# Shifting weight loads and cache conversions between the prompt-head and sample stages of a hand-ordered attention kernel

## Chip, cores and metric

One core of a Trainium2 chip. The metric is the device time of one execution in microseconds (us), lower is better.

## What is computed

One inference step of a two-layer encoder. Layer A is gated linear attention, layer B is latent attention (MLA). There are 512 prompt rows and 8 running streams ("samples") of 16 rows, each with a cache of 512 latent rows (256 wide) and 512 rotary rows (64 wide). The change touches layer B only. Cut to that:

```python
def mla_attend(q, k, v, q_offset):      # per block of queries
    s = einsum('bqhd,bshd->bhqs', qi, k) * scale
    s = where(k_chunk <= q_chunk, s, -inf)
    p = softmax(s)
    return einsum('bhqs,bshd->bqhd', p, v)

# layer B
q = rmsnorm(q_lat, q_norm) @ w_uq               # 8 heads x (128 + 64)
k = [ckv @ w_uk , krope]; v = ckv @ w_uv        # ckv: cache + new rows
o = mla_attend(q, k, v) * silu(gate)
x = x + rmsnorm(o @ w_out, norm_post)
```

For the samples, w_uk is folded into the query and w_uv is applied after attention, so that scores and context are computed directly against the cached latent rows.

## The kernel before

Every product is done as three matmuls of split operands (`mm3`, L1348 to L1352): a tensor x is kept as `hi` (a copy made by ScalarE, L840) and `lo` = x - hi (made by VectorE, L1066, or by GpSimd for two tensors of the samples). So every weight or cache tile that comes from DRAM goes through the same stations: a DMA into one of four buffers `stage` of 128x1024 f32, a `hi` copy on ScalarE (ACT), a `lo` subtraction on VectorE (DVE) or GpSimd (POOL), and only then can TensorE (PE) use it.

The order of the work is one list written by hand: `steps()` (L111) returns STEPS, a list of tuples. Each engine walks the whole list and does its part of each step, strictly in the order of the list (PARTS at L278 says which engines take part). An engine's part of a step waits for the part of the engine before it in that tuple, and for what `after(...)` names. So the place of a step in the list is its place in the queue of every engine that has a part in it.

The steps that matter here:

- `("piece", name, j)`: half a weight slab. DMA, ACT `slab_hi`, DVE `slab_lo` (L1095). `("wo","B",0)` is the first quarter of layer B's output weight, used by the steps `y0`. `"uv"` is w_uv for the samples, used by `so`.
- `("ct", b)`: the transposed latent cache of stream b. ACT writes `sT_hi` (L1011), DVE `sT_lo` (L1304). `("cr", b)`: its rotary rows. ACT writes `skS` (L1023), POOL `skL` (L820). `("cs", b)`: the latent cache again, rows on partitions. ACT writes `cn_hi` (L1032), POOL `cn_lo` (L816). All three have two sets of buffers, by b % 2.
- `("ss", b)`: the scores of stream b. PE waits for DVE's `ct b` and POOL's `cr b` (L1586 and L1587), does 17 matmuls, DVE takes the row maximum (L1327), ACT the exponential (L1035).
- `("st", b)`: PE transposes the probabilities (L1605), ACT copies `spT_hi`, DVE makes `spT_lo`.
- `("sv", b)`: PE multiplies them with `cn` (L1612), DVE scales into `ctxn` (L1335). `("cx", b)`: PE transposes `ctxn` (L1616), ACT and DVE write `qab`.
- `("y0", t)`: a 128x256 tile of the output projection for prompt rows. `("so",)`: the samples' context times w_uv, after `cx 7`.
- In `prompt_heads` (L229), for each of 8 heads: `T` transposes the probabilities of head h (DVE writes `pT_lo`), `S`/`N` are scores and softmax of head h+1, `qn`/`kh`/`qabs` the projections of head h+2, `O`/`Oh` the output of head h.

Staged loads are numbered in the order of the list (STAGED, L311). Load n goes to `stage[n % 4]`. SyncE (SP) issues load n + 4 when it comes to step n in the list and the last engine has read load n (L705, L656).

PE writes into four PSUM banks in turn. A step on PE waits until the step four places earlier among the PE steps has been read (`before_bank`, L608).

Before the change a stream's `ct` and `cr` stand in the list a whole iteration ahead of its `ss`: in iteration b of `samples` (L254) the list is `st b, ct b+3, cr b+3, cs b+1, ss b+2, cx b-1, sv b`.

Of the kernel before, what the change touches and what calls it, by code (L numbers as in the profile page):

```python
# [10 lines left out]
SB, SL = 8, 16  # L11
# [190 lines left out]
def latent_layer(out, load):  # L202
    out += [("lcn",)]
    load("kq")
    out += [("qa",), ("qas",)]
    load(("gb", 3))
    out += [("kq",), ("kqs",), ("cn",), ("och",), ("qs",)]
    load(("gb", 2))
    out += [("gb", 3, 0), ("cT", 0), ("cT", 1), ("gb", 3, 1), ("cT", 2), ("cT", 3), ("cT", 4)]
    load("uqr")  # L210
    out += [("gb", 2, 0)] + [("qT", t) for t in range(NT)] + [("gb", 2, 1)]
    load(("gb", 1))
    out += [("qr", 0), ("qr", 1), ("qr", 2), ("qrT", 0), ("gb", 1, 0), ("qrT", 1), ("qr", 3), ("qrT", 2), ("qr", 4)]
    load(("gb", 0))
    out += [("gb", 1, 1), ("qrT", 3)]
    load(("uvn", 0))
    load(("uvn", 1))
    out += [("gb", 0, 0), ("qrT", 4), ("gb", 0, 1)]
    load(("hd", 0))
    load(("hd", 1))  # L220
    out += [("vh", 0, t) for t in range(NP)] + [("vh", 1, 0), ("vh", 1, 1)]
    load(("hd", 2))
    out += [("qn", 0), ("kh", 0), ("vh", 1, 2), ("vh", 1, 3), ("qabs", 0)]
    load(("hd", 3))
    prompt_heads(out, load)
    samples(out, load)


def prompt_heads(out, load):  # L229

    for h in range(-1, HB):
        if h >= 0:
            out += [("T", h, 0), ("T", h, 1)]
        if h + 1 < HB:
            out += [("S", h + 1, 0), ("S", h + 1, 1), ("N", h + 1, 0), ("N", h + 1, 1)]
        else:
            out += [("ct", 2), ("cr", 2), ("ss", 1)]
        if h + 2 < HB:
            out += [("qn", h + 2), ("kh", h + 2)]
        if h >= 0:  # L240
            out += [("O", h), ("Oh", h)]
        if h + 2 < HB:
            out += [("qabs", h + 2)]
        if 0 <= h < 4:
            load(("hd", h + 4))
        elif h == 4:
            out += [("piece", ("wo", "B", 0), 0)]
        elif h == 5:
            out += [("ct", 0), ("cr", 0)]
        elif h == 6:  # L250
            out += [("ct", 1), ("cr", 1), ("ss", 0), ("cs", 0)]


def samples(out, load):  # L254

    for b in range(SB):
        out += [("st", b)]
        if b + 3 < SB:
            out += [("ct", b + 3), ("cr", b + 3)]
        if b + 1 < SB:  # L260
            out += [("cs", b + 1)]
        if b + 2 < SB:
            out += [("ss", b + 2)]
        if b:
            out += [("cx", b - 1)]
        if b == 4:
            out += [("piece", ("wo", "B", 0), 1)]
        if b in (5, 6):
            out += [("y0", b - 5), ("piece", "uv", b - 5)]
        if b == SB - 1:  # L270
            load(("wo", "B", 1))
            out += [("y0", 2)]
        out += [("sv", b)]
    out += [("ldk",), ("y0", 3), ("cx", SB - 1)]
# [1407 lines left out]
```

How the kernel before makes its waits and increments, by code:

```python
        def after(eng, who, *step):  # L604
            eng.wait_ge(done[who], AT[who][step])
# [43 lines left out]
        @block.sync  # L650
# [51 lines left out]
                    continue  # L702
                kind = step[0]
                if step in STAGED_NO:
                    n = STAGED_NO[step] + NSTAGE
                    if n < len(STAGED):
                        load_stage(n)
                elif kind == "lds":
                    h = step[1]
                    if h:
                        sp.wait_ge(state_out, 16 * h)
                    else:
                        after(sp, "pe", "c", NT - 1)
# [13 lines left out]
                    sp.dma_start(x1[:, 0:NP, :], dram["x_prompt"][0].rearrange("(t p) d -> p t d", p=P)).then_inc(rest_in, 16)  # L729
                    sp.dma_start(x1[:, NP, :], dram["x_sample"].rearrange("b l d -> (b l) d")).then_inc(rest_in, 16)
                elif kind == "keep":
                    t = step[1]
                    after(sp, "dve", "r", "A", t)
                    sp.dma_start(kept[:, t, :], x1[:, t, :]).then_inc(kept_out, 16)
                elif kind == "ldk":
                    after(sp, "pe", "sv", SB - 1)
                    sp.wait_ge(kept_out, 16 * NT)
                    sp.dma_start(xB[:, :, :], kept).then_inc(rest_in, 16)
                elif kind == "och":
                    after(sp, "dve", "lcn")
# [11 lines left out]
                                 xB[:, t, :]).then_inc(y_out, 16)  # L754
            sp.wait_ge(y_out, 16 * NT)
            sp.wait_ge(latent_out, 16 * 4)
            sp.wait_ge(state_out, 16 * HA)
```

## Time and profile before

| what | value |
|---|---|
| median of 3 runs | 715.56 us (714.65 to 722.47) |
| the profiled execution, its own time | 714.65 us |
| its span, first to last instruction | 712.9 us |
| PE busy | 644.5 us (90%) |
| DVE busy | 417.7 us (59%) |
| ACT busy | 291.9 us (41%) |
| POOL busy | 177.8 us (25%) |
| TensorE clock granted, mean | 0.955 of full |

The profiled execution's own time is 1.75 us more than its span; that part lies around the instructions. Times in rows are counted from the start of the span. The prompt heads end at about 594 us, the samples run from there to about 650 us, and the rest is the output projection. In a row of a timeline the first number is the start and the second the length, in us. A bracket at the end of a row gives how long that engine stood idle before it, and what released it.

### The profile page before, as it was taken

Reading aid. Unit: us, or ns where it says so; the run is one execution under the profiler, and the core shown is the slowest. Engines: PE = TensorE matmul, PEld = TensorE weight load, DVE = VectorE, ACT = ScalarE, POOL = GpSimd, SP = SyncE. Lnnn points to the kernel's source line nnn. Section 1 sums busy time; section 2 is a strip of 40 time slices with the busy share of each in tenths; the row PEclk is TensorE's granted clock in tenths of the full one; section 3 lists DMA queues with packets and bytes.
Section 4 is the critical chain, followed back from the end, with each engine's and each line's share of the span. In section 5 each row is a group of like instructions: output and inputs, shape, how many; then the busy total and the mean of one; then the engine's idle time right before and its main releaser. Section 6 shows DMA issues by size and latency. Waiting matters only on the chain.

```text
span 712.9 us, 12204 instructions
## 1 busy us (share of the span) xinstructions
PE 644.5 (90%) x4778; PEld 614.2 (86%) x4778; DVE 417.7 (59%) x608; ACT 291.9 (41%) x550; POOL 177.8 (25%) x172
## 2 busy tenths in 40 slices
PE   2696987999999988999789999999999979979995
PEld 1666985999999978999789989998899968879995
DVE  4525237755756676533767676656788876652325
ACT  5346413414324232432443342345556557851311
POOL 4500203502503505221534440021000016730004
PEclk9788898999999998999999999999999999997998
DMA  9300312622612716123323331123010125756003
GB/s 293 121 1 5 116 60 66 177 61 68 196 49 69 220 32 249 61 60 101 152 60 89 92 119 60 44 63 103 1 60 16 45 77 189 226 194 231 1 2 147
DMA packets 66538, 70.83 MB, mean 99 GB/s; under 512 B 8993, under 2 KB 60449, under 8 KB 66354
## 3 DMA queue, kind: packets, MB, share of 16 engines
q1 hardware_dynamic: 66482, 70.06, 31.0%
q8 instruction: 38, 0.62, 0.3%
q14 instruction: 18, 0.15, 0.1%
HBM read 59.27 MB, written 10.78 MB: 98 GB/s over the span
## 4 chain that ended last, share of the span: by engine, by line
PE 63%; DVE 17%; ACT 10%; issue 4%; POOL 2%; DMA 2%; SPq 0%; DVEq 0%; ACTq 0%; POOLq 0%
PE bank L1350 20%; PE bank L1351 19%; PE bank L1352 19%; DVE slab_lo L1066 4%; ACT slab_hi L840 2%; ACT prob L999 2%; DVE pT_lo L1066 1%; PE bank L1392 1%; DVE rows L1266 1%; DVE rows L1062 1%; ACT qS L840 1%; DVE hat_lo L1066 1%; DMA stage<-in_cache_ckv_dram 1%; PE bank L1529 1%; POOL stat L774 1%
## 5 line engine op out<-in xcount | busy, mean ns | idle before, releaser
L1350 PE MATMUL bank<-slab_hi,hat_hi 128*128 128x256 f32 (+1 forms) x600 | 172.6, 288 | 10.9 <-DVE hat_lo L1066 5.8
L1351 PE MATMUL bank<-slab_lo,hat_hi 128*128 128x256 f32 (+1 forms) x600 | 170.8, 285 | 0.0
L1352 PE MATMUL bank<-slab_hi,hat_lo 128*128 128x256 f32 (+1 forms) x600 | 170.7, 284 | 0.0
L1350 PEld LDWEIGHTS bank<-slab_hi,hat_hi 128*128 128x128 f32 x600 | 117.2, 195 | 13.2 <-DVE hat_lo L1066 6.2
L1351 PEld LDWEIGHTS bank<-slab_lo,hat_hi 128*128 128x128 f32 x600 | 117.8, 196 | 0.0
L1352 PEld LDWEIGHTS bank<-slab_hi,hat_lo 128*128 128x128 f32 x600 | 117.2, 195 | 0.0
L1066 DVE TENSOR_TENSOR slab_lo<-stage,slab_hi 128x1024 fp32r<-128x1024 f32 (+3 forms) x69 | 86.0, 1247 | 15.3 <-ACT slab_hi L840 13.4
L1350 PE MATMUL bank<-hat_hi,slab_hi 128*128 128x320 f32 (+1 forms) x272 | 85.6, 315 | 1.0 <-DVE slab_lo L1066 0.6
L1351 PE MATMUL bank<-hat_lo,slab_hi 128*128 128x320 f32 (+1 forms) x272 | 84.8, 312 | 0.0
L1352 PE MATMUL bank<-hat_hi,slab_lo 128*128 128x320 f32 (+1 forms) x272 | 84.7, 311 | 0.0
L840 ACT ACTIVATE slab_hi<-stage 128x1024 fp32r<-128x1024 f32 (+3 forms) x69 | 70.7, 1025 | 29.3 <-issue 14.5
L792 POOL TENSOR_TENSOR stage<-stage,gain_a_norm_pre 128x1024 f32<-128x1024 f32 (+1 forms) x25 | 46.9, 1875 | 39.8 <-DMA stage<-in_a_w_in_dram 38.0
L1350 PEld LDWEIGHTS bank<-hat_hi,slab_hi 128*128 128x128 f32 (+1 forms) x272 | 50.5, 186 | 2.4 <-ACT slab_hi L840 0.7
L1351 PEld LDWEIGHTS bank<-hat_lo,slab_hi 128*128 128x128 f32 (+1 forms) x272 | 50.6, 186 | 0.8
L1352 PEld LDWEIGHTS bank<-hat_hi,slab_lo 128*128 128x128 f32 (+1 forms) x272 | 50.5, 186 | 0.8
L1352 PE MATMUL bank<-slab_hi,oT_lo 128*128 128x256 f32 x160 | 45.3, 283 | 0.0
L802 POOL TENSOR_SCALAR stat<-stat 128x1 f32<-128x1 f32 (+1 forms) x8 | 2.5, 306 | 144.6 <-ACT junk L939 128.4
L820 POOL TENSOR_TENSOR skL<-stage,skS 128x512 fp32r<-128x512 f32 x8 | 13.8, 1726 | 93.5 <-ACT skS L840 93.5
L1350 PE MATMUL bank<-slab_hi,qS 128*128 128x256 f32 x128 | 36.8, 288 | 0.0
L1351 PE MATMUL bank<-slab_lo,qS 128*128 128x256 f32 x128 | 36.5, 285 | 0.0
L1392 PE MATMUL bank<-const,rows 128*128 128x128 f32 x120 | 17.7, 304 | 18.0 <-DVE rows L1103 15.3
L1392 PEld LDWEIGHTS bank<-const,rows 128*128 128x128 f32 x120 | 15.4, 158 | 18.7 <-DVE rows L1103 15.5
(311 smaller groups left out, 1509.0 us busy)
## 6 DMA issues: line engine op xcount, KB each, us to landing
stage<-in_a_w_in_dram SPq DMA_DIRECT2D x24, 512.0 KB, 4.7
stage<-in_b_w_in_dram SPq DMA_DIRECT2D x10, 512.0 KB, 4.2
st_s<-in_state_gla_dram SPq DMA_DIRECT2D x4, 1024.0 KB, 6.5
out_dram<-st_s SPq DMA_DIRECT2D x4, 1024.0 KB, 5.2
stage<-in_a_w_out_dram SPq DMA_DIRECT2D x8, 512.0 KB, 4.5
stage<-in_b_w_out_dram SPq DMA_DIRECT2D x8, 512.0 KB, 3.4
stage<-in_ckvT_dram SPq DMA_DIRECT2D x8, 512.0 KB, 4.2
stage<-in_cache_ckv_dram SPq DMA_DIRECT2D x8, 512.0 KB, 4.2
```

Of the source, the lines that this page charges most:

```text
L774: return pool.tensor_tensor(r, r, minus_half[:, 0:count], ALU.pow)
L792: last = pool.tensor_tensor(spot(n, i), spot(n, i), over(gain[g][:, k0:k1], cols), MUL)
L820: last = pool.tensor_tensor(skL[b][:, :], staged_as(kind, step), raw(skS[b][:, :]), SUB)
L840: return act.activation(out, in_, ACT.Copy)
L999: last = act.activation(prob[u][:, c0:c0 + i + 1, :], bank[:, j, 0:(i + 1) * P].rearrange("p (s n) -> p s n", n=P), ACT.Exp, bias=S1(("S", ...
L1062: return dve.tensor_tensor(out, a, b, op)
L1066: return dve.tensor_tensor(lo, full, raw(hi), SUB)
L1266: last = dve.tensor_scalar(qln[:, t, :], qln[:, t, :], S1(("qa",), stat2, t), None, MUL)
L1350: pe.matmul(out, a[0], b[0], start=first, stop=False)
L1351: pe.matmul(out, a[0], b[1], start=False, stop=False)
L1352: return pe.matmul(out, a[1], b[0], start=False, stop=last)
L1392: last = pe.transpose(row[:, k * P:(k + 1) * P], rows[:, t, k * P:(k + 1) * P], ident)
```

## The change

Both pieces of `wo B 0` and both pieces of `uv` are loaded and converted in `prompt_heads` (after heads 4 and 5) instead of one piece there and three in `samples`. `ct 0` moves one head earlier, `cs 0` one head earlier. `ct 2` and `cr 2` leave the end of `prompt_heads`. In `samples`, iteration b now converts `ct b+2` and `cr b+2` and then does `ss b+2` at once, and `cs b+1` follows behind it.

```diff
         else:
-            out += [("ct", 2), ("cr", 2), ("ss", 1)]
+            out += [("ss", 1)]
...
         elif h == 4:
-            out += [("piece", ("wo", "B", 0), 0)]
+            load(("wo", "B", 0))
+            out += [("ct", 0)]
         elif h == 5:
-            out += [("ct", 0), ("cr", 0)]
+            out += [("cr", 0), ("cs", 0)]
+            load("uv")
         elif h == 6:
-            out += [("ct", 1), ("cr", 1), ("ss", 0), ("cs", 0)]
+            out += [("ct", 1), ("cr", 1), ("ss", 0)]
...
     for b in range(SB):
         out += [("st", b)]
-        if b + 3 < SB:
-            out += [("ct", b + 3), ("cr", b + 3)]
+        if b + 2 < SB:
+            out += [("ct", b + 2), ("cr", b + 2), ("ss", b + 2)]
         if b + 1 < SB:
             out += [("cs", b + 1)]
-        if b + 2 < SB:
-            out += [("ss", b + 2)]
         if b:
             out += [("cx", b - 1)]
-        if b == 4:
-            out += [("piece", ("wo", "B", 0), 1)]
         if b in (5, 6):
-            out += [("y0", b - 5), ("piece", "uv", b - 5)]
+            out += [("y0", b - 5)]
```

`load(name)` appends all pieces of a slab.

## Rows read from the trace of the kernel before

**Rows 1.** The page: shares of the chain that ended last, by engine

```profile
PE 63%; DVE 17%; ACT 10%; issue 4%; POOL 2%; DMA 2%; SPq 0%; DVEq 0%; ACTq 0%; POOLq 0%
```

**Rows 2.** Busy time by stretch: us, then each engine's busy us, clock, DMA

```profile
587.00:591.00 4.00, 3.93 (x13) 3.24 (x13) 1.51 (x2) 3.87 (x6) 2.24 (x1) 0.57 0.58 189
600.00:620.00 20.00, 19.32 (x133) 17.28 (x132) 12.90 (x20) 16.62 (x26) 14.38 (x7) 1.00 0.74 230
...
652.20:662.50 10.30, 10.30 (x50) 10.30 (x50) 2.31 (x2) 2.18 (x3) 0.00 (x0) 0.50 0.28 118
```

**Rows 3.** What PE waited for, 560 to 713 us: total, times, longest

```profile
PE bank L1616 <- DVE ctxn L1335: 3.6, 3, 1.5
PE bank L1350 <- POOL skL L820: 3.6, 2, 3.4
```

**Rows 4.** Timeline of DVE in the heads 3 to 6

```profile
547.91 0.69 DVE L1062 TENSOR_TENSOR rows<-bank,rows 128x512 f32<-128x512 f32 x1
...
559.55 0.69 DVE L1062 TENSOR_TENSOR rows<-bank,rows 128x512 f32<-128x512 f32 x1
...
562.57 1.23 DVE L1066 TENSOR_TENSOR slab_lo<-stage,slab_hi 128x1024 fp32r<-128x1024 f32 x1 [0.36 <-ACT slab_hi L840]
...
571.43 0.69 DVE L1062 TENSOR_TENSOR rows<-bank,rows 128x512 f32<-128x512 f32 x1
...
575.85 1.69 DVE L1066 TENSOR_TENSOR pT_lo<-bank,pT_hi 128x640 fp32r<-128x640 f32 x2 [0.17 <-ACT pT_hi L840]
```

**Rows 5.** Timeline of ACT, the conversions behind head 5

```profile
573.29 1.06 ACT L840 ACTIVATE sT_hi<-stage 128x1024 fp32r<-128x1024 f32 x1
574.38 0.63 ACT L840 ACTIVATE skS<-stage 128x512 fp32r<-128x512 f32 x1
```

**Rows 6.** Timeline of POOL and DVE around 380 us, and POOL's cn_lo

```profile
376.64 5.29 POOL L792 TENSOR_TENSOR stage<-stage,gain_b_norm_pre 128x512 f32<-128x512 f32 x3
...
380.21 3.52 DVE L1066 TENSOR_TENSOR slab_lo<-stage,slab_hi 128x768 fp32r<-128x768 f32 x2
...
588.76 2.39 POOL L816 TENSOR_TENSOR cn_lo<-stage,cn_hi 128x1024 fp32r<-128x1024 f32 x1 [1.95 <-ACT cn_hi L840]
```

**Rows 7.** Groups of DVE by shape: count, busy us, mean ns

```profile
L1066 DVE TENSOR_TENSOR st_lo<-st_in,st_hi 128x768 fp32r<-128x768 f32 x4 | 3.8, 958 | 3.2 <-ACT st_hi L840 3.1
```

**Rows 8.** Timeline of PE, samples: starts of ss, cx, st, O

```profile
587.07 0.47 PE L1350 MATMUL bank<-sT_hi,qab_hi 128*128 128x512 f32 x1 [3.39 <-POOL skL L820]
...
591.51 0.44 PE L1350 MATMUL bank<-pT_hi,vN 128*128 128x512 f32 x1
...
593.94 0.48 PE L1350 MATMUL bank<-sT_hi,qab_hi 128*128 128x512 f32 x1
...
599.72 0.47 PE L1350 MATMUL bank<-sT_hi,qab_hi 128*128 128x512 f32 x1 [0.22 <-POOL skL L820]
...
602.59 0.40 PE L1616 MATMUL bank<-const,ctxn 128*128 128x128 f32 x2
...
604.61 0.71 PE L1605 MATMUL bank<-const,sprob 128*128 128x128 f32 x5
...
622.88 0.50 PE L1350 MATMUL bank<-sT_hi,qab_hi 128*128 128x512 f32 x1
```

**Rows 9.** Timeline of ACT and DVE in the samples, in order of time

```profile
595.19 0.71 ACT L840 ACTIVATE spT_hi<-bank 128x640 fp32r<-128x640 f32 x1
...
598.35 0.82 DVE L1327 TENSOR_REDUCE stat<-bank 128x1 f32<-128x640 f32 x1
...
599.27 0.79 ACT L1035 ACTIVATE sprob<-bank,stat 128x640 f32<-128x640 f32 x1 [0.52 <-DVE stat L1327]
...
603.49 1.06 ACT L840 ACTIVATE cn_hi<-stage 128x1024 fp32r<-128x1024 f32 x1 [0.84 <-DMA stage<-in_cache_ckv_dram]
604.58 0.80 ACT L1035 ACTIVATE sprob<-bank,stat 128x640 f32<-128x640 f32 x1
...
605.50 0.38 ACT L840 ACTIVATE qab_hi<-bank 128x256 fp32r<-128x256 f32 x1
605.91 0.71 ACT L840 ACTIVATE spT_hi<-bank 128x640 fp32r<-128x640 f32 x1
```

## The prediction

> **What bounds the kernel now.** I read the page first. The chain that ended last is 63% PE, 17% DVE and 10% ACT [rows 1], so PE is the main limit, but not everywhere. The stretches of the change say more. Among the samples, from 600 to 620 us, PE is busy 19.32 of 20 us at full clock while ACT has 16.62, DVE 12.90 and POOL 14.38 [rows 2]. PE is the bound there, and the three others convert the next streams beside it. The list of waits shows what is left to win in that stage: PE waits three times for `ctxn`, 3.6 us in all, and 3.4 us once for `skL` [rows 3]. In the prompt heads it is the other way round. One head takes 11.64 us (547.91 to 559.55) and the next, whose weight piece is 128 columns wider on both ACT and DVE, 11.88 us (559.55 to 571.43) [rows 4]. A period that follows so small an addition to ACT and DVE is set by their chain: whatever is added to DVE there is paid.
>
> **Part 1: the pieces and `ct 0` in heads 4 and 5.** Behind head 4 DVE gets two more subtractions of 1024 columns (`wo B 0` piece 1, `ct 0`). Each takes 1.23 us plus 0.03 of gap [rows 4]. ACT's copies of 1.06 [rows 5] run ahead of them. Cost 2.5 us. It could be 0 if some wait of DVE took it in, but the 0.24 us above speaks against that.
>
> Behind head 5 the list held `ct 0, cr 0` and now holds `cr 0, cs 0, uv 0, uv 1`. ACT began there at 573.29 and DVE's `pT_lo` of the next head at 575.85 [rows 4, 5]. Now, on the same clock: skS 0.67, cn_hi 1.09, then the first `slab_hi`, whose DVE half can start when its 1.06 us and 0.1 of gap are over, so at 576.2. Two `slab_lo` of 1.26 bring `pT_lo` to 578.7. That is 2.9 us later. Beside this POOL has `skL` and then `cn_lo` of 2.39 us [rows 6], which starts near 575.2 and ends near 577.6, 1.4 us after `slab_lo` could start. The trace shows how such a pair meets: at 380.21 two `slab_lo` of 768 columns took 3.52 us while POOL worked on SBUF operands until 381.93 [rows 6], where four subtractions of the same width took 0.958 us each [rows 7]. The excess of 1.6 us is nearly the overlap of 1.7 us. So I add 1.4 us. Bounds: 0 and 1.9 us.
>
> The Trainium skill says the same as a rule (SBUF — State Buffer, section "Who interferes with whom"): a DVE instruction with two SBUF inputs and a GpSimd instruction that reads SBUF exclude each other, and the later one waits for the whole of the first. It goes further than the row. By it `sT_lo` would wait for `cn_lo`, and `skL` for `sT_lo`, in every iteration of Part 3, about 0.2 us each time, and the total would be 1 us more.
>
> The waits of PE of 2.5 and 4.3 us that these additions open in the heads may also cost it its full clock. At low clock a 4 us stretch like the one behind the wait at 587.07 loses about 1.6 us (Part 3). I take 0 for it and keep up to 3 us more for the range.
>
> **Part 2: the pieces that leave the samples.** Each stood on ACT and DVE in front of a `ctxn`, for which PE waited 0.6, 1.5 and 1.5 us [rows 3]. Without them DVE needs some 0.2 us more than PE has cover for, each time. Gain 3.6 - 0.6 = 3.0 us. Bounds: 2 and 3.6. Their DMAs move with them: SP now issues four more loads behind heads 4 and 5 and three fewer from iteration 4 on, each still four loads ahead of its use. A load there had a head's 11.9 us for its way, so I count it at nothing; were it late, the wait would stand on ACT ahead of `uv`, inside the 3 us kept above.
>
> **Part 3: `ct b+2, cr b+2` straight ahead of `ss b+2`.** This decides. PE's queue is now `st b, ss b+2, cx b-1, sv b`. ACT takes `ct b+2` only after `spT_hi` of `st b`, and that needs PE's transposes of `st b`. So nothing of PE's own stands between them: PE ends `st b` and waits until ACT has made spT_hi, sT_hi and skS and POOL skL. `cx b-1` and `sv b` are ready, but stand behind `ss b+2`. The trace has this very chain, with its cover: ACT starts `spT_hi` of stream 0 at 595.19 [rows 9] and PE starts the `ss` that needed the `skL` behind it at 599.72, released by `skL` [rows 8]. That is 4.53 us. There it was the `ss` of one iteration later, and PE waited 0.22 us.
>
> First `ss` (stream 2): it began at 593.94 and will now begin when that chain ends, at 599.72, since `ct 2` takes the place that `ct 3` had. +5.8 us.
>
> Then the period from one `ss` to the next. There is a second effect: `cs b+1` now stands behind `ss b+2` on ACT, so the chain passes through the exponential too. Link by link:
>
> - `ss` on PE. At full clock 2.87 us (599.72 to 602.59). After the one wait of 3.39 us it took 4.44 us (587.07 to 591.51) [rows 8], with a granted clock of 0.57 over 587 to 591 [rows 2], that is the 1.2 GHz level for most of it. The waits to come are longer than 3.39 us, so I take 4.44.
> - from there to DVE's maximum about 0.3 (the last matmul's length), maximum to exponential 0.92 (598.35 to 599.27), exponential to the next on ACT 0.92 (604.58 to 605.50) [rows 9].
> - `cn_hi` 1.09 (603.49 to 604.58), `qab_hi` 0.41 (605.50 to 605.91) [rows 9].
> - then spT_hi to the next `ss`, 4.53.
>
> Sum 12.6 us, or 11.0 at full clock. PE's `st` of the next stream starts only 4.9 us after its `ss` (599.72 to 604.61) and 6.5 at the low start, in time for ACT. Before, five periods took 622.88 - 593.94 = 28.94 us. Now 5 x 12.6 - 0.4 (no `cx` in iteration 0) = 62.6 us: +33.7. The seventh stream's own `ss` at low clock adds 4.44 - 2.87 = 1.6 us behind that. DMA does not get late: each load still has four loads' distance, over periods twice as long.
>
> What stays: the wait of 3.4 us ahead of `ss 1` [rows 3]. It comes from O 6, Oh 6, `ct 1`, `cr 1`, and their order is unchanged. `ct 2` and `cr 2` leaving from there frees ACT and DVE while PE is the later one. Worth 0.
>
> **Sum.** 2.5 + 2.9 + 1.4 + 5.8 + 33.7 + 1.6 - 3.0 = 44.9 us. Onto the profiled execution's 714.65 us that is 759.6, say 760 us. The median of the runs is 0.9 us above the profiled one, too little to matter.
>
> The clock at the end is left as it is: from 652.2 to 662.5 PE ran at 0.50 though it was busy throughout [rows 2], 5.15 us lost. With the `ctxn` waits gone this drop may not come. Bounds 0 and -5.2; I take 0, since the last gap ahead of it (`cx 7` to `so`) stays.
>
> **Rivals.**
>
> A. Full clock in spite of the waits. For it: the drop does not follow from a wait's length alone, as 652.2 shows. Against: the longest wait in this stage did bring it. Period 11.0, so 5.8 + 25.8 in place of 5.8 + 33.7, and no 1.6: 750 us, and 745 if the drop at 652 goes too. Chance 0.11.
>
> B. The low clock persists. PE works 4.9 of 11 us or less, and at 652.2 low clock lasted 10.3 us under full load. Then `ss` takes 5.7 us, and `st` starts 9.8 us after `ss`. PE becomes the later one: 9.8, some 1.4 for transposes at half speed, 4.53, period 15.7 us. 5 periods give +49.2, last `ss` +2.9: 776 us. Chance 0.11.
>
> C. The wait does not arise, because ACT gets to `ct b+2` before PE needs it. ACT would have to run ahead of PE's `st b`, which its queue forbids. Then only the heads and the pieces count: 714.65 + 6.8 - 3.0 = 718.5 us. Chance 0.03.
>
> D. Faster. As C, and the pieces in the heads are hidden too, and PE, which no longer stops at `cx`, keeps its clock at 652.2: 714.65 - 3.0 - 5.15 = 706.5 us. It decides from the point where PE's wait ahead of each of the six `ss` is under (8.15 - 0)/6 = 1.4 us; the chain above is some 5. Chance 0.02.
>
> **How the numbers follow.** Forecast 760 us with 0.73. The 8-in-10 range takes in the bounds of the forecast (heads +3, end -5, `ss` wholly at low clock +1.2 a period) and most of A and B: 747 to 777 us. About 1% (7 us) is what a measurement can tell from no change. Slower by more than that: forecast, A and B, 0.95. Same: C, 0.03. Faster: D, 0.02.
>
> **What would show it.** Right: PE idle ahead of `ss` by some 5 to 6 us, six times, released by POOL's `skL`, about 33 us in the list of waits where 3.6 stood; starts of `ss` 12 to 13 us apart; in the samples a mean clock clearly under 1; the head behind head 4 later by 2.5 us and the one behind head 5 by 4.3 us more; no wait over 0.5 us for `ctxn`. Wrong: `ss` still 6 us apart, or PE released by a DMA there, which would put the cost on the ring of stage buffers.

## The result and the profile after

The median after the change is 767.21 us (766.32 to 770.14, 4 runs); beside it the kernel before took 715.92 us. The ratio is 1.0704, with a 95% interval of 1.0633 to 1.0776: slower by 7%. The profiled execution took 768.09 us, with a span of 766.3 us and a mean granted clock of 0.921, so 53.4 us more than the profiled execution of before. The forecast was 760 us. All stretches below come from the two profiled executions. Some executions of a kernel run in a slower state and every ratio leaves these out, so a ratio need not be the quotient of the two medians beside it.

The page of after shows that the chain that ended last has moved a little towards POOL and PE [rows 1]:

```profile
PE 67%; DVE 13%; ACT 11%; issue 4%; POOL 3%; DMA 1%; SPq 0%; DVEq 0%; ACTq 0%; POOLq 0%
```

That view hides the event: an idle PE is not named in it, and low clock counts as PE's work. The list of what PE waited for, 540 to 767 us (total us, times, longest), has it. It answers to [rows 3]:

```profile
PE bank L1348 <- POOL skL L818: 35.3, 7, 5.6
PE bank L1348 <- DVE pT_lo L1064: 8.4, 2, 5.6
PE bank L1348 <- DVE qab_lo L1064: 1.5, 1, 1.5
PE bank L1614 <- DVE ctxn L1333: 0.8, 2, 0.4
```

Where 3.6 us stood for `skL`, there are now seven waits of 35.3 us together. The `ctxn` waits fell from 3.6 to 0.8 us. The two waits for `pT_lo` in the heads were short before (0.22 and 1.28 us) and now take 8.4 us. No DMA is in the list. The row of before for them, 560 to 713 us:

```profile
PE bank L1350 <- DVE pT_lo L1066: 1.5, 2, 1.3
```

The timeline of PE of after gives the places: a row of head 6's scores and one of `O 6`, then the starts of `ss 1`, `ss 2`, `ss 3`, `ss 4` and `ss 7`, and the first matmul of `so`. It answers to [rows 8]:

```profile
567.11 0.64 PE L1348 MATMUL bank<-qlT_hi,slab_hi 128*128 128x320 f32 x1 [2.76 <-DVE pT_lo L1064]
...
586.92 0.77 PE L1348 MATMUL bank<-pT_hi,vN 128*128 128x512 f32 x1 [5.61 <-DVE pT_lo L1064]
...
596.35 0.47 PE L1348 MATMUL bank<-sT_hi,qab_hi 128*128 128x512 f32 x1 [1.91 <-POOL skL L818]
...
608.99 0.77 PE L1348 MATMUL bank<-sT_hi,qab_hi 128*128 128x512 f32 x1 [5.50 <-POOL skL L818]
...
622.31 0.77 PE L1348 MATMUL bank<-sT_hi,qab_hi 128*128 128x512 f32 x1 [5.55 <-POOL skL L818]
...
635.99 0.76 PE L1348 MATMUL bank<-sT_hi,qab_hi 128*128 128x512 f32 x1 [5.58 <-POOL skL L818]
...
677.00 0.77 PE L1348 MATMUL bank<-sT_hi,qab_hi 128*128 128x512 f32 x1 [5.58 <-POOL skL L818]
...
703.71 0.30 PE L1348 MATMUL bank<-qab_hi,slab_hi 128*128 128x128 f32 x1 [1.47 <-DVE qab_lo L1064]
```

Below, `O h` stands for the start of the first of these rows of DVE for head h, and `ss b` and `so` for the start of the step on PE. The outputs of the heads 4 to 7 and the pair of subtractions behind head 5 stand in the timeline of DVE of after, beside [rows 4]:

```profile
559.42 0.69 DVE L1060 TENSOR_TENSOR rows<-bank,rows 128x512 f32<-128x512 f32 x1
...
576.11 0.69 DVE L1060 TENSOR_TENSOR rows<-bank,rows 128x512 f32<-128x512 f32 x1 [0.53 <-PE bank L1350]
...
581.17 3.94 DVE L1064 TENSOR_TENSOR slab_lo<-stage,slab_hi 128x1024 fp32r<-128x1024 f32 x2 [2.12 <-ACT slab_hi L838]
...
591.14 0.69 DVE L1060 TENSOR_TENSOR rows<-bank,rows 128x512 f32<-128x512 f32 x1
...
603.05 0.69 DVE L1060 TENSOR_TENSOR rows<-bank,rows 128x512 f32<-128x512 f32 x1 [1.14 <-PE bank L1350]
```

Three more places of before bound the same stretches, from its timelines of DVE (`O 6`, `O 7`) and PE (`so`):

```profile
581.86 0.69 DVE L1062 TENSOR_TENSOR rows<-bank,rows 128x512 f32<-128x512 f32 x1
...
593.74 0.69 DVE L1062 TENSOR_TENSOR rows<-bank,rows 128x512 f32<-128x512 f32 x1 [0.38 <-PE bank L1352]
...
650.21 0.30 PE L1350 MATMUL bank<-qab_hi,slab_hi 128*128 128x128 f32 x1 [1.47 <-DVE qab_lo L1066]
```

With these rows and [rows 4, 8] the 53.4 us can be laid out without a remainder, beside the terms of the prediction:

| stretch | before, us | after, us | difference | predicted |
|---|---|---|---|---|
| start to `O 4` | 559.55 | 559.42 | -0.1 | 0 |
| `O 4` to `O 5` | 11.88 | 16.69 | +4.8 | +2.5 |
| `O 5` to `O 6` | 10.43 | 15.03 | +4.6 | +2.9 +1.4 |
| `O 6` to `O 7` | 11.88 | 11.91 | 0.0 | 0 |
| `O 7` to `ss 2` | 0.20 | 5.94 | +5.7 | +5.8 |
| `ss 2` to `ss 7` | 28.94 | 68.01 | +39.1 | +33.7 |
| `ss 7` to `so` | 27.33 | 26.71 | -0.6 | +1.6 -3.0 |
| `so` to the end | 62.69 | 62.59 | -0.1 | 0 |
| sum | 712.9 | 766.3 | +53.4 | +44.9 |

Three quarters of the loss lie between `ss 2` and `ss 7`. The table of stretches of after shows what state PE was in (us, then busy us of PE, PEld, DVE, ACT, POOL, granted clock, DMA share, GB/s):

```profile
567.00:573.00 6.00, 5.89 (x21) 5.70 (x22) 4.35 (x12) 2.88 (x9) 0.00 (x0) 0.50 0.46 173
...
649.67:655.01 5.34, 5.34 (x17) 4.57 (x18) 0.00 (x0) 0.00 (x0) 0.00 (x0) 0.50 0.46 154
655.01:663.30 8.29, 2.75 (x24) 2.51 (x23) 3.95 (x6) 4.72 (x7) 4.21 (x2) 0.91 0.19 60
```

Rows two and three are one period: `ss 5` alone, all of it at the 1.2 GHz level and with ACT, DVE and POOL idle; then `cx`, `sv` and `st` in 2.75 us, and 5.6 us in which PE waits while the three others work. PE and the other engines take turns.

The period before that one, link by link, from the timelines of DVE, ACT and POOL of after in order of time, beside [rows 9]:

```profile
641.62 0.82 DVE L1325 TENSOR_REDUCE stat<-bank 128x1 f32<-128x640 f32 x1 [7.01 <-PE bank L1598]
642.54 0.79 ACT L1033 ACTIVATE sprob<-bank,stat 128x640 f32<-128x640 f32 x1 [8.80 <-DVE stat L1325]
643.46 1.06 ACT L838 ACTIVATE cn_hi<-stage 128x1024 fp32r<-128x1024 f32 x1
644.55 0.38 ACT L838 ACTIVATE qab_hi<-bank 128x256 fp32r<-128x256 f32 x1
644.96 0.70 ACT L838 ACTIVATE spT_hi<-bank 128x640 fp32r<-128x640 f32 x1
645.70 1.06 ACT L838 ACTIVATE sT_hi<-stage 128x1024 fp32r<-128x1024 f32 x1
646.79 0.63 ACT L838 ACTIVATE skS<-stage 128x512 fp32r<-128x512 f32 x1
647.07 1.23 DVE L1064 TENSOR_TENSOR sT_lo<-stage,sT_hi 128x1024 fp32r<-128x1024 f32 x1
647.56 1.85 POOL L818 TENSOR_TENSOR skL<-stage,skS 128x512 fp32r<-128x512 f32 x1 [0.55 <-ACT skS L838]
```

`ss 4` began at 635.99. To the maximum 5.63 us, to the exponential 0.92, to `cn_hi` 0.92, to `qab_hi` 1.09, to `spT_hi` 0.41, and from there to the next `ss` at 649.67 4.71: 13.68 us. The links are the ones that the prediction listed (sum 12.6). The first is 0.9 us longer, the last 0.2 us, and the starts of `ss` from 608.99 on are 13.32, 13.68, 13.68, 13.67 and 13.66 us apart.

### The profile page after: what moved, and what is told of

Same layout as the page of the kernel before. It is cut to its first block, busy times and chain, and to the rows that moved or that the text cites. A ratio compares the mean times of both kernels' runs of the same rounds, so it can differ in the third digit from the quotient of the medians.

```text
span 766.3 us, 12204 instructions
## 1 busy us (share of the span) xinstructions
PE 662.1 (86%) x4778; PEld 629.3 (82%) x4778; DVE 418.6 (55%) x608; ACT 291.8 (38%) x550; POOL 177.9 (23%) x172
## 4 chain that ended last, share of the span: by engine, by line
PE 67%; DVE 13%; ACT 11%; issue 4%; POOL 3%; DMA 1%; SPq 0%; DVEq 0%; ACTq 0%; POOLq 0%
PE bank L1348 21%; PE bank L1349 20%; PE bank L1350 20%; DVE slab_lo L1064 3%; POOL skL L818 2%; ACT slab_hi L838 1%; ACT prob L997 1%; DVE pT_lo L1064 1%; PE bank L1390 1%; ACT sT_hi L838 1%; ACT cn_hi L838 1%; DVE rows L1060 1%; ACT qS L838 1%; ACT skS L838 1%; DVE hat_lo L1064 1%
## 5 line engine op out<-in xcount | busy, mean ns | idle before, releaser
L1348 PE MATMUL bank<-sT_hi,qab_hi 128*128 128x512 f32 x16 | 10.3, 641 | 35.3 <-POOL skL L818 35.3
L1348 PEld LDWEIGHTS bank<-sT_hi,qab_hi 128*128 128x128 f32 x16 | 4.6, 284 | 37.4 <-issue 34.6
```

The lines of the kernel that those rows point to most:

```text
L1348: pe.matmul(out, a[0], b[0], start=first, stop=False)
```

## The experiments

Two theories went in. T1, the prediction's: the whole loss comes from the place of `ct` and `cr` right ahead of `ss`, with PE's low clock as a multiplier, and the pieces in the heads cost 7 to 9 us. Rivals: the loss comes from the pieces and loads that moved; or the clock alone makes the period. For stretches I use `O 4` to `so` (90.66 us before, 144.29 after), because two places that no edit touches differ from one execution to the next: the start of `O 4` lies between 559.4 and 566.5 us in these profiles, and `so` to the end takes either 62.3 to 62.8 or 57.7 to 57.9 us.

**1. The look-ahead back, the pieces left in the heads.** Edit on the kernel after:

```diff
-            out += [("ss", 1)]
+            out += [("ct", 2), ("cr", 2), ("ss", 1)]
...
-        if b + 2 < SB:
-            out += [("ct", b + 2), ("cr", b + 2), ("ss", b + 2)]
+        if b + 3 < SB:
+            out += [("ct", b + 3), ("cr", b + 3)]
         if b + 1 < SB:
             out += [("cs", b + 1)]
+        if b + 2 < SB:
+            out += [("ss", b + 2)]
```

> The changed kernel with ct and cr again one iteration ahead of their ss (ct b+3, cr b+3, cs b+1, ss b+2; ct 2 and cr 2 back ahead of ss 1); the weight pieces stay in the heads. Theory 1 (the conversions exposed ahead of ss are the loss): PE's waits on skL ahead of ss 2 to ss 7 vanish, starts of ss about 5.8 us apart, what stays is the heads' 9.4 us less 3.0 us of ctxn waits: about 722 us. Theory 2 (the loss comes from the earlier weight loads, which crowd the heads and shift the ring of stage buffers): above 750 us.

722.38 us (717.86 to 725.62, 10 runs), ratio to before 1.007 (1.0034 to 1.0105). The list of PE's waits of this kernel from 540 us on:

```profile
PE bank L1350 <- DVE pT_lo L1066: 8.6, 2, 5.9
PE bank L1350 <- DVE qab_lo L1066: 1.5, 1, 1.5
PE bank L1350 <- POOL skL L820: 1.1, 2, 0.9
PE bank L1616 <- DVE ctxn L1335: 0.8, 2, 0.4
```

The `skL` waits are gone, the `pT_lo` waits remain. `ss` starts 5.62 to 5.97 us apart. So putting the order in `samples` back takes away 45 of the 51 us between the medians, and 6 stay. In the profile `O 4` to `so` is 93.39 us, only 2.7 over before, though `O 4` to `O 6` is 29.43 instead of 22.31: behind `O 6` 1.3 us come back, and these are clock: `ss 1` starts 5.2 us after `O 6` in both kernels, but here it ran at full clock (1.00 over 598.19 to 602.6, where before had 0.62 over 587.07 to 591.51). And the samples themselves are 3.1 us shorter without the pieces. The profiled execution has another 4.0 us ahead of `O 4` (563.54 to 559.55), so the 6 us are not all the pieces' doing.

**2. The order alone.** Edit on the kernel before: only the block in `samples` and the `ct 2, cr 2` ahead of `ss 1` as in the change; pieces, `ct 0` and `cs 0` stay where they were.

```diff
-            out += [("ct", 2), ("cr", 2), ("ss", 1)]
+            out += [("ss", 1)]
...
-        if b + 3 < SB:
-            out += [("ct", b + 3), ("cr", b + 3)]
+        if b + 2 < SB:
+            out += [("ct", b + 2), ("cr", b + 2), ("ss", b + 2)]
         if b + 1 < SB:
             out += [("cs", b + 1)]
-        if b + 2 < SB:
-            out += [("ss", b + 2)]
```

> The kernel before with only the order inside the samples changed (ct b+2, cr b+2, ss b+2, cs b+1; ct 2 and cr 2 gone from the end of the heads); the pieces stay where they were. Theory 1: the heads unchanged, the samples as in the changed kernel, so 716 + 5.7 + 39.1 + about 2.5 = 763 us, with six waits of 5 to 6 us on skL. Theory 2: within 3 us of 716.

766.85 us (761.47 to 767.37, 4 runs), ratio 1.0645 (1.0577 to 1.0712). The heads are as before (`O 4` at 559.56). PE's timeline has `ss` at 599.64, 612.70, 626.20, 639.77, 653.39 and 668.45, and one thing that was not expected: the last period is 15.06 us.

```profile
653.39 0.76 PE L1348 MATMUL bank<-sT_hi,qab_hi 128*128 128x512 f32 x1 [5.58 <-POOL skL L818]
...
668.45 0.76 PE L1348 MATMUL bank<-sT_hi,qab_hi 128*128 128x512 f32 x1 [7.00 <-DVE sT_lo L1064]
```

The piece of `wo` in iteration 4 stands on ACT and DVE ahead of `ct 7`. In the new order they are on the chain: the period is 1.4 us longer than the one before it. The `ctxn` waits of the other pieces, 3.6 us, are there as well.

By the medians the two parts are more than the whole: this kernel loses 50.7 us and experiment 1 loses 6.2, the whole change 51.3. The pieces do not explain that. Without them the stretch from `O 7` to `so` is 3.1 us shorter in the old order (53.41 to 56.47) and 2.9 us shorter in the new (100.66 to 103.60), so the change gets the same saving as experiment 1. From `O 4` to `so` this kernel loses 47.1 us (137.74), experiment 1 2.7 and the whole change 53.6. Of the 3.8 us left there 3.7 are low clock in the heads, which the profile of after has and that of experiment 1 has not: 2.3 us from `O 4` to `O 5` and 1.4 us from `O 6` to `O 7`. What sets the medians apart lies outside the stretch or in executions without a profile, and stays open. The profiled execution of this kernel took 761.47 us, over 5 us less than the other three.

**3. The clock taken out.** 24 matmuls of 128x512 on a constant, into the bank that `ss` overwrites, stand ahead of the waits of `ss 2` to `ss 7`. They do nothing but keep PE busy. Edit on the kernel after:

```diff
                 elif kind == "ss":
                     b = step[1]
+                    for _ in range(24 if b > 1 else 0):
+                        pe.matmul(bank[:, 0, :], const_r[:, 0:P], const_r[:, 0:512], start=True, stop=True)
                     after(pe, "dve", "ct", b)
```

> The changed kernel with 24 matmuls of 128x512 without use ahead of the waits of each ss from stream 2 on (written into the bank that ss then overwrites), so that TensorE is busy while it would wait. Theory 1 with the clock as a part of its own (2.5 us in each period of 13.7): ss at full clock takes 2.9 us and not 5.3, the period falls to about 11.2 us, five periods save 12 us and the last ss 2.5 us: about 753 us. If the waits alone make up the loss and the clock is without effect on the chain: 767 us or more, since the filler adds work.

747.66 us (745.45 to 756.41, 4 runs), ratio 1.0418 (1.0332 to 1.0504): 20 us less than after, for work that is thrown away. The table of stretches for 648 to 663 us, first of this kernel:

```profile
648.00:663.00 15.00, 14.99 (x81) 12.45 (x80) 5.46 (x8) 5.38 (x9) 6.50 (x4) 1.00 0.40 130
```

and then of after:

```profile
648.00:663.00 15.00, 8.09 (x39) 7.10 (x39) 4.25 (x7) 4.72 (x7) 5.54 (x3) 0.73 0.33 113
```

The periods are 10.92 to 11.09 us, against 11.0 in the prediction's sum at full clock. At 650.70 `skL` ended, at 650.80 `ss` began. So PE was kept busy for just as long as the chain needed. Of the excess of a period over the old 5.8, some 5.2 us are the exposed chain and 2.6 us the clock.

**4. `cr` ahead of `ct`.** If `skL` is the last link, and `sT_lo` holds POOL up, the other order should shorten the chain. Edit on the kernel after:

```diff
-            out += [("ct", b + 2), ("cr", b + 2), ("ss", b + 2)]
+            out += [("cr", b + 2), ("ct", b + 2), ("ss", b + 2)]
```

> The changed kernel with cr b+2 ahead of ct b+2 in the samples. In the changed kernel skL on POOL starts 0.5 to 0.8 us into sT_lo and takes 1.64 to 2.06 us, and PE waits for it. Theory 1 with skL held up by DVE's sT_lo: with skS first, skL (about 1.15 us by itself) runs beside ACT's sT_hi, and the chain ends with sT_lo, 4.1 us after spT_hi begins and not 4.5 to 4.7: six times 0.6 us less, about 764 us; PE's waits then end on DVE sT_lo and the length of skL is 1.2 us. If skL is 1.65 us long by itself: skL is off the chain all the same, but its length stays 1.65 us and over.

769.56 us (766.05 to 772.67, 4 runs), ratio 1.0698 (1.0627 to 1.0769): no gain. The operation did get shorter, as the groups of POOL by shape show (count, busy us, mean ns); first this kernel:

```profile
L818 POOL TENSOR_TENSOR skL<-stage,skS 128x512 fp32r<-128x512 f32 x8 | 10.5, 1316 | 97.0 <-ACT skS L838 96.8
```

and then after:

```profile
L818 POOL TENSOR_TENSOR skL<-stage,skS 128x512 fp32r<-128x512 f32 x8 | 14.0, 1756 | 104.0 <-ACT skS L838 103.8
```

The hold-up changed sides. `skS` was ready at 658.05, but `skL` stands behind `cn_lo` in POOL's queue and began only at 658.81. It then ran first, and DVE's `sT_lo`, usually 1.23 us, took longer, in the timelines of POOL and DVE of this kernel:

```profile
656.38 2.36 POOL L814 TENSOR_TENSOR cn_lo<-stage,cn_hi 128x1024 fp32r<-128x1024 f32 x1 [9.88 <-ACT cn_hi L838]
658.81 1.27 POOL L818 TENSOR_TENSOR skL<-stage,skS 128x512 fp32r<-128x512 f32 x1
...
659.24 1.92 DVE L1064 TENSOR_TENSOR sT_lo<-stage,sT_hi 128x1024 fp32r<-128x1024 f32 x1 [0.48 <-ACT sT_hi L838]
```

That goes with the Trainium skill (SBUF — State Buffer, section "Who interferes with whom"), by which a DVE instruction with both inputs in SBUF and a GpSimd instruction that reads SBUF exclude each other, and issue order decides who blocks.

From `spT_hi` to the next `ss` it is 4.57 us in such a period (656.68 to 661.26), where after has 4.71: 0.1 us gained. The periods stayed at 13.54 to 13.74. The waits are now for `sT_lo`, by turns 5.46 and 4.05 us; the timeline of PE of this kernel:

```profile
633.94 0.77 PE L1348 MATMUL bank<-sT_hi,qab_hi 128*128 128x512 f32 x1 [5.46 <-DVE sT_lo L1064]
...
647.68 0.77 PE L1348 MATMUL bank<-sT_hi,qab_hi 128*128 128x512 f32 x1 [4.05 <-DVE sT_lo L1064]
```

and the table of stretches, once for this kernel:

```profile
633.90:643.00 9.10, 9.06 (x35) 8.31 (x36) 0.82 (x1) 2.33 (x4) 0.35 (x1) 0.51 0.38 116
```

In the other kind of period `cn_lo` was out of the way in time, and `spT_hi` to the next `ss` took 3.96 us (643.72 to 647.68). But there the clock stayed at the low level through `sv` too, so `st` came 9.0 us after `ss` (642.92) instead of 7.4 (635.99 to 643.38 in after), and ACT's `spT_hi` waited 0.80 us for it. So in one period `cn_lo` took the gain and in the next slower work on PE did. Why the low level lasts longer in these periods the runs do not settle.

**5. `cs b+1` ahead of `ss b+2`**, which takes `cn_hi` off the chain behind the exponential. Edit on the kernel after:

```diff
-            out += [("ct", b + 2), ("cr", b + 2), ("ss", b + 2)]
+            out += [("ct", b + 2), ("cr", b + 2)]
         if b + 1 < SB:
             out += [("cs", b + 1)]
+        if b + 2 < SB:
+            out += [("ss", b + 2)]
```

> The changed kernel with cs b+1 ahead of ss b+2, as it stood in the kernel before; ct and cr stay straight ahead of ss. If the chain from ss to ss runs through ACT's exponential and cn_hi behind it: the period falls by cn_hi's 1.09 us, from 13.7 to 12.6 us, five times: about 762 us. If PE at low clock (ss, cx, sv, st: about 9 us from the start of ss to st) is the later one already, the period falls by less, and the time is 764 to 767 us.

764.01 us (758.9 to 767.05, 4 runs), ratio 1.0653 (1.0588 to 1.0717). The waits fell from 5.6 to 4.6 us; the periods are 14.43, 12.73, 11.56, 12.54 and 14.58 us, 13.17 on average, so 0.5 us less than after and not 1.1. Without `cn_hi` ahead of it, ACT's `spT_hi` now waits for PE's `st` (0.34 us at 644.46), and with that PE's own pace is on the chain. `st` began 8.7, 7.4, 6.3, 7.2 and 9.0 us after its `ss`, and the next `ss` 5.3 to 5.8 us after `st`. The clock was 0.50 over the 9.3 us from 610.24, and 0.76 over the 6.2 us from 637.40. So here the low clock took half of the gain.

**6. Both, with the clock taken out.** Edits 4 and 5 with 24 matmuls as in 3 came first, each alone:

> e4_cr_first (cr ahead of ct) together with the filler matmuls of e3_filler. e4 shortened the chain ahead of ss, but its periods stayed at 13.5 to 13.7 us, with sv at low clock taking 3.3 us in every other period. If the low clock took the gain: with the filler the period falls below e3's 11.05 us by what skL's place was worth, 0.5 to 0.6 us, to about 10.5 us, and from ss 2 to ss 7 it takes 52.5 us where e3 took 55.2. If the order of ct and cr is worth nothing: 55.2 us as in e3.

> e6_cs_before_ss (cs b+1 ahead of ss b+2) together with the filler. In e6 the periods went from 11.6 to 14.6 us, 13.2 on average against 13.7. If the low clock, not the chain, made them uneven: with the filler all are even and 1.1 us (cn_hi) shorter than e3's 11.05, about 9.95 us; from ss 2 to ss 7 about 50 us. If cn_hi was not on the chain: 55 us.

749.09 us (744.89 to 753.79) and 751.71 us (748.84 to 754.01), 4 runs each, with periods of 11.04 to 11.14 and 10.74 to 10.86 us. Both miss their expectation, for two reasons. In the first the chain is no shorter. PE is at full clock, yet `spT_hi` to the next `ss` takes 4.61 us (652.00 to 656.61) against 4.59 in experiment 3, and `sT_lo` ends 0.05 us ahead of `ss`. The cause is the one of experiment 4, in the timelines of POOL and DVE of this kernel:

```profile
651.69 2.41 POOL L814 TENSOR_TENSOR cn_lo<-stage,cn_hi 128x1024 fp32r<-128x1024 f32 x1 [7.35 <-ACT cn_hi L838]
654.18 1.29 POOL L818 TENSOR_TENSOR skL<-stage,skS 128x512 fp32r<-128x512 f32 x1
...
654.57 1.99 DVE L1064 TENSOR_TENSOR sT_lo<-stage,sT_hi 128x1024 fp32r<-128x1024 f32 x1 [0.50 <-ACT sT_hi L838]
```

So `cr` ahead of `ct` is worth nothing by itself even at full clock, as `cn_lo` stands ahead of `skL` on POOL. In the second the chain was shorter, `skL` ended 0.9 us ahead of `ss` (649.53 to 650.47), but 24 matmuls take 5.6 us and were the pace themselves. So the next kernel has both edits and 14 of them (3.4 us).

> The changed kernel with cr ahead of ct and cs ahead of ss, and 14 filler matmuls (3.3 us) ahead of each ss from stream 2 on. In e7 and e8 the 24 filler matmuls took 5.7 us and were themselves what ss came behind, so that neither order could show. With the shorter filler and full clock the chain from ss to ss is: ss to st on PE 4.9, st to spT_hi 0.8, spT_hi to the next ss 4.1 us, together 9.8 us; from ss 2 to ss 7 49 us, where the changed kernel takes 68.0 and e3 55.2. If the links moved were not on the chain, 11 us a period remain and 55 us; if 3.3 us of filler do not hold the clock, 12 us and more.

742.54 us (739.0 to 746.85, 4 runs), ratio 1.0396 (1.032 to 1.0473). The timeline of PE of this kernel, one period, and PE still waits behind the fillers, so the chain is what is measured:

```profile
635.49 0.50 PE L1350 MATMUL bank<-sT_hi,qab_hi 128*128 128x512 f32 x1 [0.84 <-DVE sT_lo L1066]
...
640.90 3.43 PE L1587 MATMUL bank<-const_r 128*128 128x512 f32 x14
...
645.18 0.50 PE L1350 MATMUL bank<-sT_hi,qab_hi 128*128 128x512 f32 x1 [0.85 <-DVE sT_lo L1066]
```

`ss 2` to `ss 7` takes 48.3 us (68.0 in after, 55.2 in experiment 3). A period is 9.7 us, 1.35 less than in experiment 3. Half of that is `spT_hi` to the next `ss`, 3.94 us instead of 4.59: with `cn_lo` behind it, `skL` starts right after `skS`, and `sT_lo` takes 1.33 us. The other half is `ss` to `spT_hi`, 5.8 instead of 6.5. The kernel with both edits and without filler was not run, so what of the 1.35 us would be left at low clock is not shown.

**7. The order of `cs 0` and `uv` in the heads.** The prediction charged 1.4 us to POOL's `cn_lo` holding up two `slab_lo`. Edit on the kernel after:

```diff
-            out += [("cr", 0), ("cs", 0)]
+            out += [("cr", 0)]
             load("uv")
+            out += [("cs", 0)]
```

> The changed kernel with the two uv pieces ahead of cs 0 behind head 5. Theory P (POOL's cn_lo holds DVE's slab_lo up): the pair of slab_lo takes 2.5 us and not 3.9, pT_lo of head 6 comes about 1.4 us earlier (or 1.1 us later to earlier still, as ACT has no cn_hi ahead of slab_hi: 2.5 us earlier at most), the median falls by 1.4 to 2.5 us to about 765 us. Theory Q (the length of 3.9 us is due to the pieces or their loads): the pair stays at 3.9 us and the time at 767 us.

768.86 us (768.57 to 769.71, 4 runs), ratio 1.0729 (1.0675 to 1.0784): the total shows nothing. The stretch does. In the timelines of DVE and POOL of this kernel the pair no longer meets `cn_lo`:

```profile
584.20 2.58 DVE L1065 TENSOR_TENSOR slab_lo<-stage,slab_hi 128x1024 fp32r<-128x1024 f32 x2 [1.02 <-ACT slab_hi L839]
...
586.42 2.57 POOL L815 TENSOR_TENSOR cn_lo<-stage,cn_hi 128x1024 fp32r<-128x1024 f32 x1 [1.98 <-ACT cn_hi L839]
```

2.58 us instead of 3.94, `O 5` to `O 6` 12.89 instead of 15.03, and `O 4` to `so` 140.87 instead of 144.29. Of these 3.4 us 2.1 are the edit's: 1.4 for the hold-up, and 0.7 that go with `cn_hi`, which no longer stands ahead of `slab_hi` on ACT. The other 1.4 lie from `O 6` to `O 7`, and the eight other profiles with these heads have 10.5 to 10.6 us there, so that after, with 11.91, is the exception. The profiled execution had `O 4` itself 4.1 us later than after (563.52 to 559.42), which outweighs it; with so few runs the medians cannot show a gain of 2 to 3 us.

**8. The gain of the change without its cost.** Of the change only the `ctxn` term was a gain. It can be had in the old order: the three pieces go behind `sv`. Edit on the kernel before:

```diff
-        if b == 4:
-            out += [("piece", ("wo", "B", 0), 1)]
         if b in (5, 6):
-            out += [("y0", b - 5), ("piece", "uv", b - 5)]
+            out += [("y0", b - 5)]
...
         out += [("sv", b)]
+        if b == 4:
+            out += [("piece", ("wo", "B", 0), 1)]
+        if b in (5, 6):
+            out += [("piece", "uv", b - 5)]
```

> The kernel before with the three weight pieces of the samples placed behind sv of the same iteration and not ahead of it; nothing is moved to the heads. If what the pieces cost in the samples is their place ahead of ctxn on DVE: PE's waits on ctxn fall from 3.6 to about 0.8 us, about 713 us, and 708 us if the low clock from 652 us on does not come. If they cost DMA or ACT time instead: 716 us.

712.21 us (707.86 to 720.83, 12 runs) against 716.73 for before in the same sitting: ratio 0.994 (0.9907 to 0.9974). The `ctxn` waits are 0.8 us instead of 3.6, and `O 4` to `so` is 88.66 us, 2.0 less. The rest of the 4.5 us between the medians is not located. There is one new wait of 1.63 us, for `sprob` at 618.30: ACT's `cn_hi` ahead of it waited 2.39 us for its DMA.

**9. `cr 1` and `ct 1` ahead of `O 6`**, on top of 8, against the 3.4 us wait of `ss 1`:

```diff
+        if h == 6:
+            out += [("cr", 1), ("ct", 1)]
         if h >= 0:
             out += [("O", h), ("Oh", h)]
...
-            out += [("ct", 1), ("cr", 1), ("ss", 0), ("cs", 0)]
+            out += [("ss", 0), ("cs", 0)]
```

> As b1_late_pieces, and cr 1 and ct 1 ahead of O 6 in the last heads. The wait of 3.4 us ahead of ss 1 goes through O 6, Oh 6, ct 1, cr 1. If it is their order on ACT: the wait falls below 1 us and the low clock behind it (1.6 us) does not come, 4 to 5 us less than b1_late_pieces, about 709 us. If the conversion ahead of O 6 holds up O and T instead: same as b1_late_pieces.

713.76 us (708.36 to 719.42, 12 runs), ratio 0.9947 (0.9909 to 0.9985), so no better than 8. `ss 1` starts at 584.63 instead of 587.04, and then `O 7` waits 3.93 us until 591.65. It needs `pT_lo`, and ACT's `pT_hi` for it began at 589.05, behind the exponential of `ss 0` and `cn_hi`. The wait moved one step on.

**10. Filler where the clock is lost in the old order.** On top of 8, 12 of the idle matmuls ahead of `ss 1` and 5 ahead of `so`:

```diff
                 elif kind == "ss":
                     b = step[1]
+                    for _ in range(12 if b == 1 else 0):
+                        pe.matmul(bank[:, 0, :], const_r[:, 0:P], const_r[:, 0:512], start=True, stop=True)
...
                 elif kind == "so":
+                    for _ in range(5):
+                        pe.matmul(bank[:, 0, :], const_r[:, 0:P], const_r[:, 0:512], start=True, stop=True)
```

> b1_late_pieces with 12 filler matmuls in the wait ahead of ss 1 and 5 in the wait ahead of so. If the clock falls in these gaps: ss 1 takes 2.9 and not 4.4 to 5.3 us, and from so to the end it takes 57.9 us in every run and not 62.6 in some: a median of about 708 us, with less spread than b1's 707.9 to 720.8. If the falls start elsewhere: the same as b1, 712 us.

708.56 us (706.35 to 711.16, 6 runs) against 718.47 for before: ratio 0.9893 (0.9845 to 0.9942). This is the lowest median of all, but its interval overlaps that of experiment 8 (0.9907 to 0.9974). The table of stretches, 648 to 664 us, first of this kernel:

```profile
648.00:664.00 16.00, 15.68 (x131) 15.15 (x130) 5.75 (x6) 4.04 (x6) 0.00 (x0) 1.00 0.46 188
```

and then of before, where the drop of [rows 2] lies in it:

```profile
648.00:664.00 16.00, 14.53 (x86) 14.32 (x85) 4.59 (x6) 4.03 (x6) 0.00 (x0) 0.68 0.46 181
```

`so` to the end is 57.85 us instead of 62.69. But experiment 8 without any filler had 57.92 us and a clock of 1.00 there in its profile, so the profiles do not show that the five matmuls are the cause. Ahead of `ss 1` they helped little: `ss 1` ran at full clock (590.24 to 593.1), and `O 7` then waited 1.27 us.

## Why the prediction was right, and where its size was off

- **That it is slower, by what mechanism, and how often**: right. PE waited for `skL` ahead of each of the six `ss` by 5.50 to 5.58 us, and experiments 1 and 2 show that this order by itself makes nearly the whole loss: without it 1.007, with it alone 1.0645.
- **First `ss`, +5.8**: measured +5.7.
- **Five periods, +33.7**: measured +39.1. This is the step that was mis-sized. "I take 4.44" for `ss` at low clock came from the one row in which the clock came back within the step [rows 2, 8]. Here it did not come back before the end of `ss`: 5.35 us (635.99 to 641.35). That is 0.9 us a period. It was in the range ("`ss` wholly at low clock +1.2 a period") but not in the sum. The last 0.2 us: `sT_lo` starts 2.11 us after `spT_hi` (644.96 to 647.07), where the chain that gave 4.53 had 1.90, and `skL` ends 1.1 us behind `sT_lo` in both. The prediction had 1 us more in all if the Trainium skill's rule held, with `sT_lo` waiting for `cn_lo`. The size came out so, 5 x 0.2 us, but the path is not shown. `sT_lo` began at 647.07 behind both `cn_lo` (end 647.01) and DVE's own `spT_lo` (end 647.03), and before has the same 2.11 us at 608.02 behind `spT_lo` alone, with `cn_lo` over at 607.07. Only in the period from 608.99 did the two overlap: `sT_lo` took 1.64 us beside `cn_lo`. Experiment 3 confirms the other links: 11.05 us at full clock where 11.0 had been summed.
- **The heads, 2.5 + 2.9 + 1.4**: 2.5 became 4.8. After a wait that grew from 0.22 to 2.76 us PE fell to the low level (0.50 over 567 to 573), which the prediction had put at 0 with 3 us kept for it. Nine profiles have the same list up to `O 5`. In five of them `O 4` to `O 5` took 14.4 us, in two 15.5, and in two 16.7 (after and experiment 7); with the same wait (2.74 in experiment 1) the clock stayed at 1.00 in the first kind. So 2.5 was right for the work, and up to 2.3 us of low clock come on top in some executions. The pair of `slab_lo` took 3.94 us, and 2.58 in experiment 7, so 1.4 for POOL's hold-up, as predicted.
- **The last `ss` and the `ctxn` waits, +1.6 - 3.0**: measured -0.6. The `ctxn` part is right (2.8 us in the list of waits). The last `ss` cost 2.5 instead of 1.6, the same error as in the periods.
- **What stays**: right in these two executions, and in part by luck. `ss 1` still starts 5.2 us after `O 6`, now with a wait of 1.91 us instead of 3.39, and `O 6` to `O 7` is unchanged. But that rests on the clock having fallen once more in `ss 1` (0.62 over 596.35 to 600.8): the eight other profiles with these heads have waits of 0.4 to 1.2 us there and `O 6` to `O 7` in 10.5 to 10.6 us. The low clock behind `so` is still there.
- **Rival A** (full clock) is what experiment 3 built: 747.66 us where 750 was given. **Rival B** (the low level through `sv` as well) is not after, but the level is there in every second period of experiment 4, with a period of 13.7 us and not 15.7. **C and D** fell with the list of waits.

The deviation of 8.5 us (53.4 to 44.9) is 5.4 in the periods, 2.3 in the first of the two heads, 0.3 in the second, and 0.8 behind `ss 7`, less 0.3 in small terms.

## What to carry to other kernels

In an in-order queue, look at what independent work of the waiting engine lies between a step and the work that its conversion needs first. Here one iteration of look-ahead on ACT and POOL was worth 45 us, though every engine did the same work. Side work goes behind, not ahead of, the operation that another engine waits for. A wait on TensorE costs its length, and it can cost the burst behind it at half clock as well; price the whole burst, not the shortest drop that the trace happens to show.

## What the runs showed of the hardware

- The low level can take back what a shorter chain of ACT, DVE and POOL gains. In experiment 5 an operation of 1.1 us left the chain and a period fell by 0.5 us, as PE's `st` came 6.3 to 9.0 us after `ss`; at full clock (6) it came 4.8 to 5.0 us after it.
- DVE and POOL hold each other up, and the queue order on POOL decides which: `skL` took 1.27 us when it began first and 1.85 us when `sT_lo` had begun ahead of it; `sT_lo` took 1.92 us behind `skL` and 1.23 us otherwise.
- 24 matmuls of no use per wait took 20 us off the whole. They ran where PE would have idled, and `ss` behind them ran at full clock. The Trainium skill (TensorE: Matmul & The Clock Gate, section "HAM oscillation — how this bites in real kernels") describes a PE that falls back after each wait for a DMA and starts every burst throttled; the clock of 0.50 over `ss 5` here agrees, and 1.00 with the filler.
- The same wait in the same code did and did not bring the low level: 2.76 us ahead of 567.11 in after, clock 0.50 from 567 to 573; 2.74 us ahead of 571.22 in experiment 1, clock 1.00 from 571.1 to 577.1.
- The low level also comes under full load: `so` to the end took 62.3 to 62.8 or 57.7 to 57.9 us, with one drop to the low level in it or none (0.56 over 705 to 715 in after), and PE busy on both sides. What tips it stays open; a single profile can carry 5 us of it.
